# Attention scores from keys stacked high over low, and taps moved to GpSimd

### What is the reference?

```python
hn = _rmsnorm(h, mix_norm_g[i])
proj = jnp.einsum('bld,dc->blc', hn, w_in[i])
q, k, v, ca, cg = jnp.split(
    proj, [SB_WIDTH, 2 * SB_WIDTH, 3 * SB_WIDTH, 3 * SB_WIDTH + CONV_CHANNELS], axis=-1)
...
z = jnp.einsum('bqhd,bkhd->bhqk', qi, k).astype(jnp.float32) * scale
...
log_beta = jax.nn.log_sigmoid(z)
log_1m_beta = jnp.where(mask, jax.nn.log_sigmoid(-z), 0.0)
rev = lax.cumsum(log_1m_beta, axis=3, reverse=True)
excl = jnp.concatenate([rev[..., 1:], jnp.zeros_like(rev[..., :1])], axis=-1)
w = jnp.where(mask, jnp.exp(log_beta + excl), 0.0)
return jnp.einsum('bhqk,bkhd->bqhd', w.astype(v.dtype), v)
...
u = a * jax.nn.sigmoid(gate)
u = lax.conv_general_dilated(
    u, dw_w.astype(u.dtype)[:, None, :], window_strides=(1,),
    padding=[(CONV_KERNEL - 1, 0)],
    dimension_numbers=('NWC', 'WIO', 'NWC'), feature_group_count=c)
...
h = h + jnp.einsum('blc,cd->bld', mixed, w_out[i])
hn = _rmsnorm(h, ffn_norm_g[i])
g = jnp.einsum('bld,df->blf', hn, w_gate[i])
u = jnp.einsum('bld,df->blf', hn, w_up[i])
h = h + jnp.einsum('blf,fd->bld', jax.nn.silu(g) * u, w_down[i])
```

### What was edited?

The keys' high and low parts now share one tensor of 128 partitions per head: for head 0 the high part lies on partitions 0 to 63 and the low part on 64 to 127, for head 1 the other way round. The high part of the queries is stored on both halves. One product on 128 rows gives high by high plus high by low, and a second one on 64 rows adds the low part of the queries by the high keys. VectorE makes the low parts, in two instructions per group, each from one half of the partitions onto the other; ScalarE makes the high parts in two instructions. GpSimd has 16 taps and VectorE 15. The scores, gates and scan of a pair are now two steps, one per head, with a product of attention (in pair 0 a convolution piece) between them.

```diff
     HEAD = PIECE // 4
-    DVE_TAPS = 18
+    DVE_TAPS = 15
     SPLITS = weights.shape[0] - QC
...
             [("raw_w", [P, 3, PIECE], F32)])
-        xt_back, k_hi, k_lo, k_f, v_f, raw_k = region(
+        xt_back, k_parts, k_f, v_f, raw_k = region(
             "region_keys", 4 * T + 2,
             [("xt_back", [P, KD // 2, T], F32)],
-            [("k_hi", [P, T], F32R), ("k_lo", [P, T], F32R), ("k_f", [P, T], F32), ("v_f", [P, T + 2], F32)],
+            [("k_parts", [P, 2, T], F32R), ("k_f", [P, T], F32), ("v_f", [P, T + 2], F32)],
             [("raw_k", [P, 4, PIECE], F32)])
...
         mix_lo = keep("mix_lo", [P, 2 * CH, P], F32R)
-        q_f, q_hi, q_lo, raw_q = region(
-            "region_q", 3 * CH * P,
-            [("q_f", [P, CH, P], F32), ("q_hi", [P, CH, P], F32R), ("q_lo", [P, CH, P], F32R)],
+        q_f, q_twice, q_lo, raw_q = region(
+            "region_q", 4 * CH * P,
+            [("q_f", [P, CH, P], F32), ("q_twice", [P, 2, CH, P], F32R), ("q_lo", [P, CH, P], F32R)],
             [("raw_q", [P, PIECE], F32)])
...
                 ("k", 2): [("wt", a, 1), ("av", a, 0), ("wt", a, 2)],
-                ("v", 0): [("av", a, 1), ("av", a, 2), ("wt", a, 3), ("wt", a, 4), ("z", p)],
+                ("v", 0): [("av", a, 1), ("wt", a, 3), ("wt", a, 4), ("z", p, 0), ("av", a, 2), ("z", p, 1)],
                 ("v", 1): [("split", 2 * p + 3), ("av", a, 3), ("av", a, 4)],
...
+
+        def head_rows(e):
+            return slice(DH * e, DH * e + DH)
...
-            def keys_lo(p, g):
-                c0, n = GROUPS[g]
-                pool.wait_ge(k_hi_done, 3 * p + g + 1)
-                pool.tensor_tensor(k_lo[:, c0:c0 + n], k_f[:, c0:c0 + n], k_hi[:, c0:c0 + n].bitcast(F32),
-                                   ALU.subtract).then_inc(k_lo_done, 1)
-
...
-            for g in range(3):
-                keys_lo(0, g)
-            POOL_TAPS_AT = {(1, 0): 1, (1, 1): 1, (1, 2): 4, (2, 0): 1, (2, 1): 1, (2, 2): 3}
-            some_taps(2)
+            POOL_TAPS_AT = {(1, 0): 1, (1, 1): 2, (1, 2): 4, (2, 0): 2, (2, 1): 1, (2, 2): 3}
+            some_taps(3)
             for step in ORDER:
                 if step[0] == "keys":
-                    keys_lo(*step[1:])
                     some_taps(POOL_TAPS_AT.get(step[1:], 0))
...
                     act.wait_ge(z_ready, 6 * p)
-                act.activation(k_hi[:, c0:c0 + n], k_f[:, c0:c0 + n], ACT.Copy).then_inc(k_hi_done, 1)
-
-            def gates_of(p):
+                for e in range(2):
+                    act.activation(k_parts[head_rows(e), e, c0:c0 + n], k_f[head_rows(e), c0:c0 + n], ACT.Copy).then_inc(k_hi_done, 1)
+
+            def gates_of(p, e):
                 if p:
                     act.wait_ge(t_ready, t_count(("wt", p - 1, 4)))
-                for e in range(2):
-                    for g, (c0, n) in enumerate(GROUPS):
-                        act.wait_ge(z_ready, z_count(p, e, g))
-                        act.activation(gates[:, e, c0:c0 + n], ps[:, Z_BANKS[g], 0:n], ACT.Sigmoid,
-                                       scale=-SCALE).then_inc(z_evac, 1)
+                for g, (c0, n) in enumerate(GROUPS):
+                    act.wait_ge(z_ready, z_count(p, e, g))
+                    act.activation(gates[:, e, c0:c0 + n], ps[:, Z_BANKS[g], 0:n], ACT.Sigmoid,
+                                   scale=-SCALE).then_inc(z_evac, 1)
...
             act.wait_ge(q_scaled, 1)
-            act.activation(q_hi[:, :, :], q_f[:, :, :], ACT.Copy).then_inc(q_hi_done, 1)
+            for e in range(2):
+                act.activation(q_twice[head_rows(e), e, :, :], q_f[head_rows(e), :, :], ACT.Copy).then_inc(q_hi_done, 1)
+            for e in range(2):
+                act.activation(q_twice[head_rows(1 - e), e, :, :], q_f[head_rows(e), :, :], ACT.Copy).then_inc(q_hi_done, 1)
             conv_gate(0)
-            gates_of(0)
+            gates_of(0, 0)
+            gates_of(0, 1)
             conv_gate(1)
...
+            def keys_lo(p, g):
+                c0, n = GROUPS[g]
+                for e in range(2):
+                    dve.wait_ge(k_hi_done, 6 * p + 2 * g + e + 1)
+                    last = dve.tensor_tensor(k_parts[head_rows(1 - e), e, c0:c0 + n], k_f[head_rows(e), c0:c0 + n],
+                                             k_parts[head_rows(e), e, c0:c0 + n].bitcast(F32), ALU.subtract)
+                last.then_inc(k_lo_done, 1)
+
...
-            def scan(p):
-
-                for e in range(2):
-                    dve.wait_ge(z_evac, z_count(p, e, 2))
-                    if p == e == 0:
-                        dve.wait_ge(floor_done, 3)
-                    dve.tensor_tensor_scan(out=gates[:, e, :], data0=gates[:, e, :], data1=floor[:, :],
-                                           initial=1.0, op0=ALU.mult, op1=ALU.max).then_inc(scanned, 1)
+            def scan(p, e):
+
+                dve.wait_ge(z_evac, z_count(p, e, 2))
+                if p == e == 0:
+                    dve.wait_ge(floor_done, 3)
+                dve.tensor_tensor_scan(out=gates[:, e, :], data0=gates[:, e, :], data1=floor[:, :],
+                                       initial=1.0, op0=ALU.mult, op1=ALU.max).then_inc(scanned, 1)
...
                 evac(i)
-            dve.wait_ge(q_hi_done, 1)
-            dve.tensor_tensor(q_lo[:, :, :], q_f[:, :, :], q_hi[:, :, :].bitcast(F32), ALU.subtract).then_inc(q_lo_done, 1)
+                keys_lo(0, i - 3)
+            for e in range(2):
+                dve.wait_ge(q_hi_done, e + 1)
+                dve.tensor_tensor(q_lo[head_rows(e), :, :], q_f[head_rows(e), :, :], q_twice[head_rows(e), e, :, :].bitcast(F32),
+                                  ALU.subtract).then_inc(q_lo_done, 1)
             conv_glu(0)
             conv_u(0)
-            scan(0)
+            scan(0, 0)
+            scan(0, 1)
             conv_glu(1)
...
                                           ALU.add).then_inc(taps_joined, 1)
+                    kind, p, g = UNITS[i - 1]
+                    if kind == "k":
+                        keys_lo(p, g)
                     evac(i)
...
-            def scores(p):
+            def scores(p, e):
                 pe.wait_ge(k_lo_done, 3 * p + 3)
                 if p == 0:
-                    pe.wait_ge(q_lo_done, 1)
-                    pe.wait_ge(q_scaled, 1)
+                    pe.wait_ge(q_lo_done, 2)
+                    pe.wait_ge(q_hi_done, 4)
                     pe.wait_ge(unit_evac, FIRST)
-                q, keys = (q_hi, q_lo), (k_hi, k_lo)
-                for e in range(2):
-                    rows = slice(DH * e, DH * e + DH)
-                    for g, (c0, cols) in enumerate(GROUPS):
-                        before = z_count(p, e, g) - 3
-                        if before > 0:
-                            pe.wait_ge(z_evac, before)
-                        for s, m in PASSES:
-                            last = pe.matmul(ps[:, Z_BANKS[g], 0:cols], q[s][rows, p, :], keys[m][rows, c0:c0 + cols],
-                                             start=(s == m == 0), stop=(s == 1))
-                        last.then_inc(z_ready, 1)
+                rows = head_rows(e)
+                for g, (c0, cols) in enumerate(GROUPS):
+                    before = z_count(p, e, g) - 3
+                    if before > 0:
+                        pe.wait_ge(z_evac, before)
+                    pe.matmul(ps[:, Z_BANKS[g], 0:cols], q_twice[:, e, p, :], k_parts[:, e, c0:c0 + cols], start=True, stop=False)
+                    last = pe.matmul(ps[:, Z_BANKS[g], 0:cols], q_lo[rows, p, :], k_parts[rows, e, c0:c0 + cols], start=False, stop=True)
+                    last.then_inc(z_ready, 1)
...
                 conv_or_query(n)
-            scores(0)
-            for n in range(CH + 2, QC):
+            scores(0, 0)
+            conv_or_query(CH + 2)
+            scores(0, 1)
+            for n in range(CH + 3, QC):
                 conv_or_query(n)
```

More of the change, by code:

```diff
@@ L629, in _ @@
                 elif step[0] == "z":
-                    gates_of(step[1])
+                    gates_of(*step[1:])
                 elif step[0] == "av" and step[2] == 4:
@@ L875, in _ @@
                 elif step[0] == "z":
-                    scan(step[1])
+                    scan(*step[1:])
                 elif step[0] == "av" and step[2] == 4:
@@ L1151, in _ @@
                 elif step[0] == "z":
-                    scores(step[1])
+                    scores(*step[1:])
                 elif step[0] == "vt":
```

### Where does the old version spend its time?

One profiled execution on the slowest core, in us unless ns is written; L12 is line 12 of the kernel. 1 busy time (PEld: TensorE's weight loads), 2 busy tenths in 40 slices (PEclk: granted clock), 3 DMA queues, 4 the chain that ended last, 5 costly groups with the idle time before them and its releaser, 6 DMA issues.

```text
span 309.3 us, 4335 instructions; the slowest of 8 cores (301.9 to 309.3 us)
## 1 busy us (share of the span) xinstructions
PE 292.8 (95%) x1596; PEld 259.7 (84%) x1596; DVE 223.9 (72%) x306; ACT 151.2 (49%) x233; POOL 90.1 (29%) x74
## 2 busy tenths in 40 slices
PE   8779999999999999997999989999999999999991
PEld 3669999998998999997999858778888888888881
DVE  2369506787879988897547597479877797778944
ACT  4398203330146022522225759757865578655742
POOL 3056023004469936871210146960000000000001
PEclk9978899988999999999999999988888888888998
DMA  6999236666210020102032779999999999990001
GB/s 139 261 312 347 114 82 192 215 201 233 102 69 0 2 69 20 51 0 70 0 138 51 288 212 321 310 316 350 326 343 326 305 336 331 337 333 4 0 2 68
DMA packets 16149, 55.48 MB, mean 179 GB/s; under 512 B 1920, under 2 KB 2688, under 8 KB 16128
## 3 DMA queue, kind: packets, MB, share of 16 engines
q1 hardware_dynamic: 16128, 55.20, 54.7%
HBM read 54.67 MB, written 0.52 MB: 178 GB/s over the span
## 4 chain that ended last, share of the span: by engine, by line
PE 75%; DVE 9%; POOL 5%; DMA 4%; ACT 3%; issue 1%; SPq 1%; POOLq 0%; ACTq 0%; DVEq 0%
PE ps L1188 19%; PE ps L1049 18%; PE ps L1210 10%; PE ps L998 9%; PE ps L1012 6%; PE ps L1067 4%; DMA xt_front<-window_t 4%; PE ps L1103 4%; DVE conv L722 3%; POOL late L470 3%; PE ps L1088 2%; POOL early L470 2%; DVE early L728 1%; DVE v_f L801 1%; DVE v_lo L817 1%
## 5 line engine op out<-in xcount | busy, mean ns | idle before, releaser
L1049 PE MATMUL ps<-ht_hi,early 128*128 128x346 f32 (+1 forms) x288 | 73.0, 328 | 0.7 <-DVE u L699 0.7
L1049 PEld LDWEIGHTS ps<-ht_hi,early 128*128 128x128 f32 x288 | 50.7, 190 | 1.9 <-issue 1.6
L1049 PE MATMUL ps<-ht_lo,early 128*128 128x346 f32 (+1 forms) x144 | 46.4, 322 | 0.0
L1188 PE MATMUL ps<-late,h_hi 128*128 128x512 f32 x96 | 33.7, 435 | 0.0
L722 DVE SCALAR_TENSOR_TENSOR conv<-u,par,conv 128x128 f32<-128x128 f32 x68 | 33.1, 548 | 0.1
L495 POOL TENSOR_SCALAR var<-sumsq 128x1 f32<-128x1 f32 x1 | 0.2, 190 | 97.3 <-ACT junk L682 97.3
L574 ACT ACTIVATE k_hi<-k_f 128x346 fp32r<-128x346 f32 (+1 forms) x12 | 5.7, 492 | 46.3 <-DVE k_f L796 46.3
L1188 PE MATMUL ps<-early,h_hi 128*128 128x512 f32 x80 | 28.0, 435 | 0.0
L1049 PEld LDWEIGHTS ps<-ht_lo,early 128*128 128x128 f32 x144 | 27.4, 190 | 0.0
L998 PE MATMUL ps<-x_own_t,raw 128*128 128x158 f32 (+1 forms) x192 | 27.3, 305 | 0.0
L1210 PE MATMUL ps<-late,act_hi 128*128 128x512 f32 x80 | 27.3, 425 | 0.0
(11 more groups left out here) (162 smaller groups left out, 627.8 us busy)
## 6 DMA issues: line engine op xcount, KB each, us to landing
raw<-weights SPq DMA_DIRECT2D x52, 512.0 KB, 7.9
raw_k<-weights SPq DMA_DIRECT2D x16, 512.0 KB, 9.2
raw_w<-weights SPq DMA_DIRECT2D x9, 512.0 KB, 9.0
raw_floor<-weights SPq DMA_DIRECT2D x8, 512.0 KB, 9.4
xt_back<-window_t SPq DMA_DIRECT2D x4, 520.0 KB, 13.2
raw_u<-weights SPq DMA_DIRECT2D x4, 512.0 KB, 9.5
raw_q<-weights SPq DMA_DIRECT2D x4, 512.0 KB, 10.3
xt_front<-window_t SPq DMA_DIRECT2D x3, 520.0 KB, 11.2
```

The source lines that it names most:

```text
L1049: last = pe.matmul(ps[:, unit_bank(i), 0:cols], w[s][:, k, :], ht[m][:, k, c0:c0 + cols], start=(k == 0 and s == m == 0), stop=(k == KD - ...
L1188: last = pe.matmul(ps[:, GU_BANKS[f % 3], :], ht2[s][:, 2 * j + k, :], w[m][:, k, :], start=(j == k == 0 and s == m == 0), stop=(j == 3 an ...
```

### What were the times without the change?

| What | Before |
|---|---|
| median of 3 runs (lowest, highest) | 308.94 us (308.6, 309.39) |
| the profiled execution, its own time | 311.12 us |
| its span on the slowest core (core 6) | 309.3 us |
| TensorE busy | 292.8 us, 95% |
| VectorE busy | 223.9 us, 72% |
| ScalarE busy | 151.2 us, 49% |
| GpSimd busy | 90.1 us, 29% |
| busy from 75 to 95 us: TensorE, VectorE, ScalarE, GpSimd | 19.15, 16.73, 5.01, 12.19 us |
| busy from 95 to 130 us: the same | 35.00, 31.48, 11.86, 25.35 us |
| busy from 130 to 170 us: the same | 38.40, 28.24, 12.99, 11.05 us |
| low parts of the keys on GpSimd | 12, 941 ns each |
| high parts of the keys on ScalarE | 12, 492 ns each |

### What happened to the run time?

New time over old: 1.116, so slower.

The kernel after takes 344.64 us (344.31 to 344.8), against 309.16 us before in the same comparison: a ratio of 1.116 (95% interval 1.113 to 1.119), 35.5 us slower. The profiled execution took 344.31 us; its slowest core, core 3, has a span of 342.6 us.

A forecast was written before the change was run, and what follows sets the result against it. It took TensorE as full from 72 to 145 us, VectorE as tight beside it. Pair costs less gains gave about plus 5 us, taken as plus 3.6 because buffers may hide some: 312.5 us, range 305 to 318.

The forecast's parts named there:

- the slowdown that it named: First key phase, pair 1: VectorE's taps beside GpSimd's unpaused taps slow from 0.46 towards 0.79 us each, adding 2 us.
- gains that it counted against it: Shorter scores, minus 1.0 us each in pairs 0, 2 and 3, and 3.0 us given back in pair 2.
- Removed from TensorE: Scores: one product of three per head and group goes, 24 in all at 0.16 us, 1.0 us per pair.
- VectorE's own work: Low parts of the keys: six added subtractions per pair on 64 partitions, about 2.9 us per pair.
- ScalarE's two halves: High parts in two instructions: 0.45 us more in each of three VectorE waits of a key phase, 1.4 us.
- GpSimd's taps without a pause: GpSimd runs 16 taps back to back from 73 us, slowing VectorE's taps beside it: 2 us in pair 1.
- The give-back of 3 us in pair 2: Pair 2: GpSimd has finished its taps, so VectorE's work there gets 3 us back.
- Pair 0: First pair: fewer score products on TensorE, minus 1.0 us, with no cost set against it.
- the tail: Stretch after the attention: shifts along with it, with no change of its own.

### Why the direction was right and the time far outside the range

A key phase is the stretch in which TensorE makes the three key units of a pair; VectorE evacuates them, makes low parts, and fills the rest with convolution taps, 26 of them in the first one, which is that of pair 1.

The forecast was slower, 312.5 us with a range to 318; the kernel took 344.64 us. The direction was not luck, as the slowdown that it named is the main cause, but that term was far too small, and gains that it counted against it did not come. The main cause of the 35.5 us is VectorE's key phases beside GpSimd's taps, about 20 us: without 15 of GpSimd's 16 taps the kernel took 323.9 us. The second is the score products of 64 rows between products of 128, about 14 us: with both products on 128 rows it took 331.02 us. The two differences, 20.7 and 13.6 us, make 34.3 of the 35.5 us, but no run had both, and they are not a clean division: leaving the taps out also spares VectorE a slowdown that the kernel before had already, and either change shortens the scores of pair 1 (8.4 us after, 5.0 without the taps, 4.5 with equal heights). The parts put into the kernel before one by one cost 3.5 us for the taps alone (312.43 us), 15.6 us for the low parts of the keys on VectorE (324.51 us) and 15.2 us for the stacked scores (324.12 us); that this sum is 34.3 us too is in part chance, as the last kernel has a wait of its own of 4.09 us for GpSimd's low parts.

**Removed from TensorE: wrong in sign.** The forecast took one product in three away at the spacing of the products before, 0.16 us, and gained 1.0 us per pair. But all products before have 64 rows, and those after alternate between 128 and 64. Two products with the same columns then begin 0.35 us apart at the full clock, so the 12 of a pair take 4.1 us (2.11 and 2.03 us for the two heads) where 18 took 3.0 us: 1.2 us more, and at the half clock, in pairs 0 and 1, more again. The trace of before, core 6, had shown the step already, at the end of the scores of pair 1:

```profile
98.33 0.31 PE L1067 MATMUL ps<-k_hi,q_lo 64*128 64x346 f32 x1
98.57 0.42 PE L1049 MATMUL ps<-ht_hi,early 128*128 128x346 f32 x1
98.83 0.32 PE L1049 MATMUL ps<-ht_lo,early 128*128 128x346 f32 x1
```

From the last score of 64 rows to the next unit of 128 rows are 0.24 us, and 0.26 us to the product behind it, where neighbours stand 0.16 us apart: 0.18 us for one change of height. The Trainium skill's TensorEngine Tiling (Array Packing), under Key Properties, says that changing the tiling mode drains TensorE; the 0.19 us more ahead of each product here (0.35 against 0.16 us), and 0.18 us between products of equal heights even at a clock of 0.81, agree.

**VectorE's own work: about right.** The forecast priced six subtractions per pair at 2.9 us; undisturbed, the pairs take 1.04 us each, 3.1 us. ScalarE's two halves added 0.64 us to each longer wait (1.05 to 1.69 us) where 0.45 us was taken. With one tap on GpSimd, so that both run undisturbed, the first key phase takes 23.0 us, against 22.4 us before.

**GpSimd's taps without a pause: the mechanism seen, the size missed by far.** The forecast added 2 us in the first key phase for VectorE's slower taps. The 26 taps took 23.1 us there instead of the 14.1 us of the kernel before (6.47, 2.33, 2.16, 1.74 and 1.39 us on core 0), 9.0 us more, and the three pairs of low parts 7.5 us instead of the 3.1 us that they take undisturbed, 4.4 us more: 13.4 us where 2 were put. With the 3.1 us of undisturbed low parts and 1.9 us in the three waits for ScalarE, that is 18.4 of the 20.0 us by which the phase grew. Against the kernel with one tap on GpSimd, whose 26 taps took 8.0 us, the slowdown is 19.5 us; 6.1 us of it the kernel before had already. The step that failed is the price: the 14 taps that open the phase were priced as slowing from 0.46 us towards 0.79 us each, and 2 us cover only part of them, though the 0.46 us already lay between 0.33 us alone (4.58 us for 14) and 0.87 us beside GpSimd (12.12 us for 14), and the new low parts and the rest of the taps were priced as if undisturbed. GpSimd's 16 taps last as long as this phase does, so all of VectorE's work in it met them. The give-back of 3 us in pair 2 did not come: that stretch grew by 7.7 us. VectorE was relieved there, but TensorE, busy 39.3 of the 40.4 us with slower scores and a clock of 0.85, no longer waited for it. The Trainium skill's SBUF — State Buffer, under Who interferes with whom, says that a VectorE instruction with two SBUF inputs contends with a GpSimd instruction that reads SBUF; those 12.12 and 4.58 us agree.

**Putting the pauses back does not help.** With GpSimd waiting for the keys as before, the first key phase shrinks by 8.8 us, the following two grow by 3.4 and 4.7 us, and the kernel takes 341.81 us. In the kernel before, with the low keys on GpSimd, the same 15 and 16 taps with those waits cost 3.5 us. So neither three more taps nor their spacing is the loss by itself; they cost what they do once the low keys are in VectorE's queue. There the first key phase ends with low parts that the scores need, behind four taps of VectorE: with the low keys alone moved to VectorE the last one, 0.51 us long, ended at 101.95 us and the scores began at 102.0 us, after a phase of 34.9 us. In that run GpSimd had lost its pauses too, so how much the place in the queue costs by itself is not shown.

**Pair 0 and TensorE's clock: not in the forecast.** Pair 0 was put down as a gain of 1.0 us, with nothing for the low parts that VectorE makes there, and the tail was to shift along with the attention. In the kernel after TensorE waits 4.55 us in pair 0 for the low part of the queries, which stands behind low keys on VectorE, and then 6.61, 5.99 and 3.53 us in the first key phase; the granted clock behind the first and the last two of those waits is 0.50 (1.2 GHz), score products begin 0.59 us apart there, and the first unit after the scores of pair 1 takes 5.6 us instead of 3.9. The wait in pair 0 and the slower scores behind it are most of the 6.3 us lost ahead of pair 1. The clock is most of the 7.7 us lost behind the first key phase: with one tap on GpSimd, where the clock is 1.00 in it, the same stretch took 35.2 us instead of 40.4. The feed-forward, on the other hand, ran at 1.00 instead of 0.85 and took 89.3 instead of 98.9 us on core 0; on the slowest core about as much had been lost to a clock of 0.81 ahead of it.

Left open: why 0.81 is granted now in the feed-forward, now in the attention. What the kernel takes with the low keys ahead of VectorE's taps in its queue, and with equal heights in the scores besides, was not measured.

### What carries over to other kernels?

A product that is taken away is priced by the spacing in the new mix of shapes: check whether the row count of neighbouring products changes. Filling the short operand up with zeros to the height of its neighbours gave 13.6 us back here. When work is moved from GpSimd to VectorE, count what both will then read from SBUF at the same time, stretch by stretch, with the undisturbed and the disturbed duration of the same instruction (here 0.33 and 0.87 us per tap); a mean over both hides the factor of 2.6. The part that TensorE waits for may do better ahead of the filler in the engine's queue; that was not tried here.

### What did the runs show of the hardware?

- Products of 128 and 64 rows in turn began 0.35 us apart at the full clock and 0.40 us at 0.81; with as many columns, products of 64 rows alone began 0.16 us apart at the full clock and products of 128 rows alone 0.18 us at 0.81.
- VectorE's taps, both inputs in SBUF, took 4.58 us for 14 with a single GpSimd instruction of 1.05 us among them and 12.12 us beside GpSimd's taps, while GpSimd's own tap of some 2.5 us (1.18 and 1.27 us) was hardly longer than the 1.05 and 1.28 us of the kernel before. Evacuations of the keys from PSUM did not change: 0.51 us in both kernels.
- After a wait of 5.99 us and a second of 3.53 us TensorE's granted clock was 0.50, and the scores behind them began 0.59 us apart.
